# A mixture of experts on one core: steps that take aligned blocks of the sorted token list, outputs summed in place order

## The edit

Steps now work on aligned blocks of the sorted list (places 0 to 127, 128 to 255, and so on; four blocks): a step for each of the 32 experts on the block in which it starts, and three for the experts that cross into the blocks 1, 2 and 3. The gate of each place is put into `slot_of`, zero for places of other experts, and multiplied into the hidden values, in the instruction that already multiplied the two projections. VectorE adds a step's output to a sum `Y` in SBUF, in place order. Each of the four blocks is split into high and low part once, and put on the tokens by the transposed gather matrix (`put`, turned once). The small matrix products that fetched a step's gates (`turn`) are gone. On the way to the experts: the tables of the extra steps are made in another way and partly after the gather, the first step reads `XG` directly, the last piece of the output projection is taken by token tile, and projections and transposes of the attention part stand in another order.

```diff
+NB = TOP_K * SEQ // CAP
+EXTRA = NB - 1
 WORK = NE + EXTRA
-XGW = TOP_K * SEQ + CAP
+XGW = TOP_K * SEQ
...
-DURING = [[1, 3, 5], [7, 9, 11], [13, 15, 17], [18], [19], [20], [21, 22], [], [23, 24], [25, 26], [27, 28],
+DURING = [[1, 7], [3, 9], [5, 11], [13, 15], [17, 18], [19, 20], [21, 22], [23], [24, 25], [26, 27], [28],
           [29, 30]]
...
+            def turn_places():
+                for n in range(2):
+                    out = wait_empty(pe, l, f"tp{n}")
+                    for b in range(2):
+                        for t in range(TT):
+                            o = (2 * n + b) * CAP
+                            ins = pe.transpose(out[:, b * SEQ + t * P:b * SEQ + (t + 1) * P],
+                                               Pall[:, t, o:o + CAP].bitcast(F32), ident)
+                    fill(l, f"tp{n}", ins)
...
-                pe.wait_ge(xs_ready, s + 1)
+                first = isinstance(s, int) and s == 0
+                if first:
+                    for n in range(2 * KC):
+                        wait_emptied(pe, l, f"xg{n}")
+                else:
+                    pe.wait_ge(xs_ready, s)
+                tokens = XG[:, :, 0:CAP] if first else xs[par]
...
-            def put_back(s, first=False, last=False):
-                pe.wait_ge(put_ready, s + 1)
-                for half in range(2):
-                    moe_emptied(pe, use_output(s, half))
+            def put_back(blk):
+                pe.wait_ge(y_lo_ready, blk + 1)
                 for b in (0, 2, 1, 3):
                     t, half = b // 2, b % 2
-                    if first:
+                    if blk == 0:
                         wait_empty(pe, l, f"acc{b}")
                     for n, y_ in enumerate((y_hi, y_lo)):
-                        ins = pe.matmul(bank[b][:, :], put[:, t * P:(t + 1) * P], y_[:, half * 512:(half + 1) * 512],
-                                        start=first and n == 0, stop=last and n == 1)
-                    if last:
+                        ins = pe.matmul(bank[b][:, :], put[:, blk, t * P:(t + 1) * P],
+                                        y_[:, half * 512:(half + 1) * 512], start=blk == 0 and n == 0,
+                                        stop=blk == NB - 1 and n == 1)
+                    if blk == NB - 1:
                         ins.then_inc(once("experts_done"), 1)
-            def turn(s):
-                pe.wait_ge(pick_ready, s + 1)
-                out = moe_empty(pe, use_turned(s))
-                for t in range(TT):
-                    table = tg[:, t, 4 * s:4 * s + 4] if isinstance(s, int) else tg[:, t, bass.ds(4 * s, 4)]
-                    ins = pe.matmul(out[:, 0:4], pick[:, t, :], table, start=t == 0, stop=t == TT - 1)
-                ins.then_inc(bank_filled[6], 1)
...
-                if not first:
-                    put_back(s - 1, first=isinstance(s, int) and s == 1)
-                turn(s)
+                if first:
+                    turn_places()
                 turn_hidden(s)
             step_(0, 0, first=True)
             step_(0, 1)
-            with pe.Fori(1, WORK // 2) as h:
+            with pe.Fori(1, NE // 2) as h:
                 step_(h, 0)
                 step_(h, 1)
-            step_(WORK // 2, 0)
+            step_(NE // 2, 0)
+            for blk in range(EXTRA - 1):
+                step_((NE + 1 + blk) // 2, (NE + 1 + blk) % 2)
+                put_back(blk)
             down_slot(WORK - 1, WORK, 0)
-            put_back(WORK - 1, last=True)
+            put_back(EXTRA - 1)
+            put_back(NB - 1)
...
                 soft(l, u, n, Sb2, u < 8)
-                for p in fills[:1]:
-                    ahead(l, PROJ_AT[p])
...
                 pT_evac(l, u, n, pT2)
+                for p in fills[:1]:
+                    ahead(l, PROJ_AT[p])
+                if u == 11:
+                    turned_r(["dT0", "dT1"], lambda g: aux_r[:, g * 512:(g + 1) * 512], 4)
                 for p in fills[1:]:
                     ahead(l, PROJ_AT[p])
...
-            def output_hi(s, step, j):
-                wait_piece(act, moe_piece(step, j))
-                act.wait_ge(put_ready, s + 1)
-                for half in range(2):
-                    act.activation(y_hi[:, half * 512:(half + 1) * 512], bank[6 + half][:, :], ACT.Identity,
-                                   scale=gate_of[:, 0:1]).then_inc(y_hi_ready, 1)
+            def block_hi(blk):
+                act.wait_ge(y_added, 2 * (NE + blk))
+                if blk:
+                    act.wait_ge(y_used, blk)
+                act.activation(y_hi, Y[:, blk * D:(blk + 1) * D], ACT.Copy).then_inc(y_hi_ready, 1)
...
-            norm(2 * LAYERS + 2, lambda h, t: wait_emptied(act, l, f"w{2 * h + 1}"))
+            norm(2 * LAYERS + 2, lambda h, t: wait_emptied(act, l, f"w3_{t}" if h else "w1"))
+            table(ACT.Exp)
...
+                norm_bias(2 * LAYERS + 2)
+                for t in range(TT):
+                    if t == 0:
+                        dve.wait_ge(once("out2_tile0_done"), 1)
+                    else:
+                        wait_piece(dve, piece(l, i0 + 3))
+                    name = f"w3_{t}"
+                    xs_ = x[:, t, 3 * CW:4 * CW]
+                    empty(l, name, tt(xs_, bank[use_of(l, name)[0]][:, 0:CW], xs_, ALU.add))
+                    wait_emptied(dve, l, name)
...
-            then(dve.tensor_copy(slot_place[:, :, 0:NE], placed))
-            then(dve.tensor_copy(base_f[:, 0:NE], start_f))
-            then(dve.tensor_scalar(over_at, start_f, float(CAP), None, ALU.add))
-            then(dve.tensor_scalar(over, total, float(CAP), None, ALU.is_gt))
-            then(dve.tensor_tensor_scan(over_rank, ones_p[:, 0:NE], over, 0.0, ALU.mult, ALU.add))
-            for o in range(EXTRA):
-                then(dve.scalar_tensor_tensor(over_hot, over_rank, float(o + 1), over, ALU.is_equal, ALU.mult))
-                then(tt(picked, placed, bc(over_hot, 1, TT), ALU.mult))
-                then(dve.tensor_reduce(slot_place[:, :, NE + o], picked, AX, ALU.add))
-                then(tt(picked, slot_gate[:, :, 0:NE], bc(over_hot, 1, TT), ALU.mult))
-                then(dve.tensor_reduce(slot_gate[:, :, NE + o], picked, AX, ALU.add))
-                then(tt(over_tmp, over_hot, iota[:, 0:NE], ALU.mult))
-                then(dve.tensor_reduce(extra_f[:, o:o + 1], over_tmp, AX, ALU.add))
-                then(tt(over_tmp, over_hot, over_at, ALU.mult))
-                then(dve.tensor_reduce(base_f[:, NE + o:NE + o + 1], over_tmp, AX, ALU.add))
-            v_ = slot_place[:, :, NE:WORK]
-            then(dve.tensor_scalar(v_, v_, float(-CAP), None, ALU.add))
+            then(tt(end_f, start_f, total, ALU.add))
+            edge = iota[:, 0:TOP_K * SEQ:CAP]
+            then(tt(from_start, bc(start_f, 1, NB), bc(edge, 2, NE), ALU.subtract))
+            then(dve.tensor_scalar(from_start, from_start, 1.0, None, ALU.add))
+            then(tt(from_end, bc(end_f, 1, NB), bc(edge, 2, NE), ALU.subtract))
+            then(dve.tensor_scalar(from_end, from_end, 1.0, None, ALU.add))
+            then(dve.tensor_scalar(in_block, from_start, 0.0, None, ALU.is_ge))
+            then(dve.tensor_reduce(block_of, in_block.rearrange("p b e -> p e b"), AX, ALU.add))
+            then(dve.tensor_scalar(block_of, block_of, -1.0, None, ALU.add))
+            then(dve.tensor_scalar(base_f[:, 0:NE], block_of, float(CAP), None, ALU.mult))
+            for k in range(1, NB):
+                ins = dve.memset(base_f[:, NE + k - 1:NE + k], float(k * CAP))
+            then(ins)
             then(dve.memset(base_f[:, WORK:WORK + 1], 0.0))
-            dve.tensor_copy(base_ids[:, :], base_f).then_inc(once("bases_ready"), 1)
+            then(dve.tensor_copy(base_ids[:, :], base_f))
+            then(dve.tensor_scalar(base_f, base_f, float(D // CAP), None, ALU.mult))
+            dve.tensor_copy(out_ids[:, :], base_f).then_inc(once("bases_ready"), 1)
             dve.wait_ge(once("bases_ready"), 1)
...
-            tg4 = tg.rearrange("p t (s c) -> p t s c", c=4)
-            tok = const("token")
-            then(dve.tensor_copy(tg4[:, :, :, 0], bc(tok, 2, WORK)))
-            then(dve.memset(tg4[:, :, :, 3].bitcast(F32), 0.0))
-            then(dve.tensor_copy(tg4[:, :, :, 1], slot_gate))
-            then(tt(tg4[:, :, :, 2], slot_gate, tg4[:, :, :, 1].bitcast(F32), ALU.subtract))
+            def crossing_experts():
+                then(dve.tensor_scalar(crossing, from_start[:, 1:NB, :], 0.0, None, ALU.is_lt))
+                then(dve.scalar_tensor_tensor(crossing, from_end[:, 1:NB, :], 0.0, crossing, ALU.is_gt, ALU.mult))
+                then(tt(in_range[:, 1:NB, :], crossing, bc(iota[:, 0:NE], 1, EXTRA), ALU.mult))
+                then(dve.tensor_reduce(extra_f, in_range[:, 1:NB, :], AX, ALU.add))
+                then(dve.tensor_scalar(extra_f, extra_f, -1.0, 0.0, ALU.add, ALU.max))
```

(134 more changed lines are left out.)

137 lines of the change are left out of this document (65 added, 72 removed).

## The program it belongs to

```python
def hier_moe(h, w_group, b_group, w_router, b_router, w_e_gate, w_e_up, w_e_down):
    hf = h.reshape(b * t, d)                       # 256 x 1024
    g_top = jnp.argmax(g_logits, axis=-1)          # one of 4 groups of 8 experts
    e_w, e_idx = lax.top_k(jax.nn.softmax(e_logits, axis=-1), TOP_K)   # TOP_K = 2
    e_w = e_w / e_w.sum(axis=-1, keepdims=True)
    ids = g_top[:, None] * EXPERTS_PER_GROUP + e_idx
    gates = jnp.einsum('nk,nke->ne', g_w * e_w, jax.nn.one_hot(ids, N_EXPERTS, dtype=jnp.float32))
    out = jnp.zeros_like(hf)
    for e in range(N_EXPERTS):                     # 32 experts, D_EXPERT = 512
        a = jax.nn.silu(hf @ w_e_gate[e]) * (hf @ w_e_up[e])
        out = out + gates[:, e:e + 1].astype(hf.dtype) * (a @ w_e_down[e])
    return out.reshape(b, t, d)

# the layer: x = x + mixed @ w_out;  x = x + hier_moe(rmsnorm(x), ...);  return rmsnorm(x)
```

## Baseline

| what | before |
|---|---|
| time, median of 3 runs | 1920.53 us |
| profiled execution: its time, its span | 1921.21 us, 1919.2 us |
| TensorE (PE) busy | 1764.6 us, 92% of the span |
| VectorE (DVE) busy | 1306.7 us, 68% |
| ScalarE (ACT) busy | 1045.4 us, 54% |
| HBM traffic | 376.79 MB read, mean 197 GB/s |
| 1140 to 1180 us (end of attention part): PE, DVE, ACT busy of 40 us | 37.38, 21.94, 13.78 |
| 1180 to 1220 us (norm, router, sort): the same | 17.02, 21.48, 10.00 |
| 1220 to 1260 us (sort, gather, first expert) | 28.23, 28.48, 20.42 |
| 1260 to 1880 us (experts): PE busy in each stretch | all of it |
| 1880 to 1920 us (last expert, final norm) | 26.10, 24.76, 17.82 |

### Its profile

How to read it: one execution, slowest core, us unless ns; L and a number is a source line. 1 busy time by engine, 2 the same in 40 slices (tenths; PEclk the granted TensorE clock), 3 DMA queues, 4 the chain that set the end, 5 groups by cost and what they waited for, 6 DMA issues and landing times.

```text
span 1919.2 us, 27710 instructions
## 1 busy us (share of the span) xinstructions
PE 1764.6 (92%) x10496; PEld 1564.6 (82%) x10496; DVE 1306.7 (68%) x1441; ACT 1045.4 (54%) x1078; POOL 0.2 (0%) x4
## 2 busy tenths in 40 slices
PE   7988899989898999799889887599999999999997
PEld 7977899979777999698878876488888888888885
DVE  5786444457865444654435455689999999999996
ACT  4254443443544343433323443288888888888885
POOL 0000000000000000000000000000000000000000
PEclk9988999989788999899979988599999999999998
DMA  7232454532322554343312322278888888888883
GB/s 268 89 132 71 150 192 176 187 118 91 131 87 92 193 197 177 136 180 111 132 45 89 110 110 83 83 299 338 333 338 329 339 333 338 330 331 333 337 334 153
DMA packets 53380, 378.81 MB, mean 197 GB/s; under 512 B 6048, under 2 KB 6336, under 8 KB 8000
## 3 DMA queue, kind: packets, MB, share of 16 engines
q1 hardware_dynamic: 52240, 374.78, 52.5%
q10 hardware_dynamic: 1072, 3.09, 0.5%
HBM read 376.79 MB, written 1.05 MB: 197 GB/s over the span
## 4 chain that ended last, share of the span: by engine, by line
PE 85%; DVE 8%; ACT 4%; issue 3%; DMA 0%; ACTq 0%; DVEq 0%
PE banks L589 23%; PE banks L590 23%; PE banks L591 23%; PE banks L1100 3%; PE banks L684 2%; PE banks L623 2%; PE banks L710 2%; DVE arena L1551 2%; PE banks L653 1%; PE banks L1118 1%; PE banks L696 1%; ACT w_hi L1156 1%; ACT arena L1248 1%; PE banks L866 1%; DVE w_lo L1551 1%
## 5 line engine op out<-in xcount | busy, mean ns | idle before, releaser
L1551 DVE TENSOR_TENSOR w_lo<-raw,w_hi 128x2048 fp32r<-128x2048 f32 x293 | 669.6, 2291 | 219.7 <-ACT w_hi L1156 182.2
L1156 ACT ACTIVATE w_hi<-raw 128x2048 fp32r<-128x2048 f32 x138 | 263.3, 1910 | 370.5 <-PE banks L591 345.6
L1483 ACT ACTIVATE w_hi<-raw 128x2048 fp32r<-128x2048 f32 x155 | 295.2, 1917 | 56.5 <-PE banks L591 54.9
L589 PE MATMUL banks<-w_hi,xT_hi 128*128 128x256 f32 (+2 forms) x912 | 304.7, 334 | 9.8 <-issue 6.8
L591 PE MATMUL banks<-w_lo,xT_hi 128*128 128x256 f32 (+2 forms) x912 | 300.4, 329 | 0.0
L590 PE MATMUL banks<-w_hi,xT_lo 128*128 128x256 f32 (+2 forms) x896 | 293.9, 328 | 0.0
L589 PE MATMUL banks<-xT_hi,w_hi 128*128 128x256 f32 x968 | 280.4, 290 | 0.5 <-DVE xT_lo L1551 0.5
L590 PE MATMUL banks<-xT_hi,w_lo 128*128 128x256 f32 x968 | 278.2, 287 | 0.0
L591 PE MATMUL banks<-xT_lo,w_hi 128*128 128x256 f32 x968 | 277.8, 287 | 0.0
L589 PEld LDWEIGHTS banks<-w_hi,xT_hi 128*128 128x128 f32 x912 | 178.4, 196 | 26.3 <-issue 9.1
L589 PE MATMUL banks<-w_hi,aux_r 128*128 128x512 f32 x472 | 185.8, 394 | 9.8 <-DVE aux_r L1756 4.7
(11 more groups left out here) (284 smaller groups left out, 2392.2 us busy)
## 6 DMA issues: line engine op xcount, KB each, us to landing
raw<-in_stream SPq DMA_DIRECT2D x301, 1024.0 KB, 4.8
xT<-in_stream SPq DMA_DIRECT2D x52, 1024.0 KB, 4.8
cc<-in_cc SPq DMA_DIRECT2D x1, 1185.0 KB, 13.7
lc<-in_lc ACTq DMA_DIRECT2D x2, 570.5 KB, 4.8
x<-in_x SPq DMA_DIRECT2D x1, 1024.0 KB, 4.9
out<-nat SPq DMA_DIRECT2D x1, 1024.0 KB, 4.0
lrow<-in_lrow ACTq DMA_DIRECT2D x2, 288.0 KB, 6.5
arena<-in_masks SPq DMA_DIRECT2D x1, 512.0 KB, 16.5
```

What stands on the lines that cost most here:

```text
L589: pe.matmul(out, stat[0], mov[0], start=first, stop=False)
L1156: act.activation(w_hi[:, s, :], raw[:, s, :], ACT.Copy).then_inc(hi_ready, 1)
L1483: act.activation(w_hi[:, j % SLOTS, :], src, ACT.Copy).then_inc(hi_ready, 1)
L1551: return dve.tensor_tensor(out, a_, b_, op)
```

## A guess before measuring

TensorE set the pace in the experts; after the change TensorE, DMA and VectorE would be close, at 17.4 us a step. Savings of 45 + 5 + 7 - 1 = 56 us gave 1864 us, range 1845 to 1886 us.

## Measured

Faster: a run takes 3.2% less time than it did.

The changed kernel takes 1858.18 us (median of 4 runs, 1854.32 to 1868.94), beside 1921.26 us (median of 4) for the kernel before on the same chips. The ratio is 0.9681, 95% interval 0.9636 to 0.9725. The profiled execution has a span of 1853.0 us, 66.2 us less than before.

The account below looks back on a forecast made before the run.

Parts of the forecast that it names:

- The router, the output projection and the new order in attention give perhaps 7 us: Outside the experts: router, output projection by token tile and reordered attention together save perhaps 7 us.
- A step gets 1.4 us shorter, to 17.4 us, 45 us in all: Expert steps: without put-back matmuls and gate products, 18.83 us falls to 17.4, saving 45 us over 32 steps.
- Three engines close together: Expert steps: TensorE needs 16.7 us, DMA 16.8, VectorE some 16.3 plus gaps, so a step takes 17.4 us.
- The way to the experts gets about 7 us shorter, less what is given back: Before the experts: shorter tables save about 5 us, direct first-block read 2 us; tables after the gather return some.
- The 8.6 us of the forecast: Before the experts: claimed time from the matrix of places to the end of the next gathered-token copy, mostly extra-step tables.
- The end loses 1.5 us: Tail: adding, splitting and putting back the whole last block costs about 1.5 us.
- The rival, a slower kernel: Expert steps: register read and addition waits stop VectorE over 2 us, step 19.3 us, about 1926 us; slower 0.03.

## Review

### Why the prediction came out where it did

The measured 1858.18 us lies in the predicted range (1845 to 1886 us, likeliest 1864), but the sum came near it by luck, through errors that cancel: the experts gave far less than forecast, and attention far more.

**The main cause.** The largest single piece of the gain that a run took apart is the order of ScalarE's work in an attention unit: it now copies the turned probabilities out of PSUM before it splits the unit's first weight piece. With that order alone put back, the kernel took 1881.6 us, 23.4 us more than the changed one, and TensorE waited 21.3 us for those copies instead of 3.1 us. With all of attention put back it took 1895.88 us, 37.7 us more. So about six tenths of the 63 us (1921.26 less 1858.18) are attention's. The list of projections per unit put back alone gave 1863.13 us, 5.0 us more; the moved transposes were not put back by themselves. In the kernel before, the wait was in the trace, 19.9 us in 12 waits of up to 1.9 us each, the length of one weight split (line 1248 is the copy there, line 696 the transposes):

```profile
PE banks L696 <- ACT arena L1248: 19.9, 12, 1.9
```

The Trainium skill, PSUM — Partial Sum Buffer, section "Engine vs sequencer instructions", says that ScalarE's queue is strictly first in, first out. The traces agree: behind a split that waits for TensorE, the copy that TensorE waits for stood still as well.

Clock was lost beside the waits. With ScalarE's old order put back, TensorE was granted 0.95 of its full clock in the attention units, and 1.00 with the new one; it was busy for 9.0 us more there with the same matmuls, beside 17.1 us more of idle time. That the waits made the clock fall was not tested by itself.

**The router, the output projection and the new order in attention give perhaps 7 us.** This is the step that failed most. Attention and the output projection gave 44.2 us, and the norm, the router and the sort about 3 us. The prediction had put these together at 7 us, gave no reason for it, and named no row of the attention units: its rows were all from the sort and the experts.

**A step gets 1.4 us shorter, to 17.4 us, 45 us in all.** It became 0.72 us shorter, 18.11 us in the mean, and the 32 steps from step 1 to step 33 gave 22.4 us. That TensorE would lose about 2.1 us of work a step was nearly right: by the starts of the matmuls the put-back (the eight matmuls that put a step's output back on the tokens) took 1.84 us, as forecast, and the gate products 0.14 us where 0.3 was estimated. The prediction allowed 0.7 us a step above TensorE's own work, for three engines that come close together, and it was 1.4 us. What it left out is the handoff: the put-back had stood between the last projection and the transposes of the hidden values, and without it TensorE waits 1.0 us a step for VectorE's product (24.4 us in 25 steps). Counted between the starts of matmuls, the wait costs 1.13 us. Every other step has some 0.3 us more, whose cause stays open.

**Three engines close together.** The forecast that TensorE, the weight stream and VectorE would come near each other held, but their order was left open. Taking the handoff out of the way by itself, with the transposes moved behind the next step's first weight piece, brought nothing (1864.85 us): ScalarE then waited 75 us in 450 us for weights, and the steps spread from 17.0 to 20.5 us. With only half of each expert weight piece brought from HBM on top of that, it took 1845.89 us at a pitch of 17.65 us. With half the bytes but the handoff left, it took 1853.78 us at a pitch of 18.12 us. So in the changed kernel the handoff sets the pitch, with the stream right behind it.

**The way to the experts gets about 7 us shorter, less what is given back.** From the norm to the first product it became 10.7 us shorter; of this, 7.3 us lie between the second half of the matrix of places and the first product (20.6 us before, 13.3 after). By the traces the mechanism held, though no run took it apart: the gather no longer stops for the tables of the extra steps, and the first step reads the gathered tokens directly. The 8.6 us of the forecast end where the next copy of gathered tokens starts, and not where it ends. The rest lies in the norm, the router and the sort, which had been counted under the 7 us. TensorE's granted clock from the norm to the first product also rose, from 0.58 to 0.71.

**The end loses 1.5 us.** It lost 13.8 us: 8.0 in the last step, and 5.8 behind it. The term counted the work of the last block and left out where it stands. Each block is split behind the weight splits of its step, and TensorE waits 5.06, 2.86 and 2.47 us for three blocks, 10.4 us. Behind each of these waits its granted clock was 0.50, and the eight matmuls of a block took 3.4 to 3.8 us, where they took 2.03 us at 1.00; that adds 4.8 us.

**The rival, a slower kernel.** That the register read and the waits of each addition would stop VectorE did not happen: the two additions took 1.28 us together, with no gap ahead of them.

### What to carry to other kernels

Before costing a change by the work that it removes, ask what that work was covering: here matmuls that followed a projection hid the handoff of its result, and half of what their removal was worth turned into a wait. In an engine with one queue, put the short copy that another engine waits for ahead of the long operation that itself has to wait; many waits of the length of one operation, all at the same line, point to it. Count a wait of TensorE at more than its own length: in the tail here the matmuls behind it ran at the lower clock level. When a total comes out as forecast, compare it stretch by stretch before believing the reasons: here 22 us stood in the place of 45 in the steady steps, and 44 us in attention and the output projection alone, where 7 had been put for these and the router.

### What the runs showed of the hardware

TensorE's clock fell in the tail while it waited, and its matmuls paid. After idle stretches of 5.06 and 2.86 us, each with a wait of 1.0 us and four transposes shortly before, it was granted 0.50, and eight matmuls took 3.78 and 3.44 us, beside 2.03 us at 1.00. The wait of 1.0 us in each steady step left the clock at 1.00.

The weight stream ceased to keep up at a DMA share of 0.93 to 0.95. With the transposes later it moved 342 to 348 GB/s in each 100 us, and ScalarE waited for single pieces by up to 2.3 us. The Trainium skill, Perfetto Trace Analysis, section "Roofline", puts the practical ceiling of a lone core at about 120% of 358 GB/s. By that, an estimate of some 430 GB/s, the stream would have had room for a pitch of about 14.6 us (6.29 MB a step). Single stretches of 5 us did come near it, up to 423 GB/s, but no stretch of 100 us did, with four buffers and transfers issued as buffers come free. Whether more buffers would give it was not tried.

Whether the time spreads close to that limit stays open. The four runs of the changed kernel lie within 14.6 us of each other and those with attention as before within 12.3 us, and the trace of the latter has single steps of up to 19.3 us and 42 us of waits for weights in 450 us. With half the bytes two runs lay 1.3 us apart and the steps within 0.3 us, which would point to the stream. But two other kernels with the full stream and the same expert part, those with the projection list and with ScalarE's order put back, had four runs each within 4.2 and 3.1 us.
